# Keys, values and first queries projected together, over weight pieces of a quarter

### What is the reference?

```python
def rms_norm(x, g):
    return x * rsqrt(mean(x * x, -1) + EPS) * g

h = rms_norm(x, norm_g)                       # (4096, 1024)
q, k, v, z_a, u_b, z_b, g_a, g_b = split(h @ w_in)   # q 512, k 128, v 128, z_a 512, ...
attn = windowed_gqa(q, k, v, attn_sink) * silu(z_a)  # |t - s| <= 128, ALiBi, sink logit
pool = multiscale_pool(u_b, pool_w, pool_scale) * silu(z_b)
merged = sigmoid(g_a) * (attn @ w_branch_a) + sigmoid(g_b) * (pool @ w_branch_b)
out = rms_norm(x + merged @ w_out, final_norm_g)
```

### What does the change do?

The first query tile joins keys and values: k and v weights are loaded and split in quarters (128 x 256), q0 in halves, ten pieces in all, interleaved with the input slices. TensorE's order becomes k/v slice 0, 1, q0 slice 0, 1, k/v slice 2, then k/v slice k and q0 slice k-1. The squares are still summed as before, but ScalarE squares slices 4 to 7 after it has split the weights of q1, and the reduction moves from behind slice 0 of q1 to behind slice 3; the transposes of rstd move from behind slice 4 of q1 to behind slice 0 of q2. The load of q1's weights uses a buffer of the early pieces and so waits until all ten are split. Five loads of constants become one contiguous load and one of the final gain, both issued later. ScalarE scales the eight distance tables of the attention bias before it takes the high part of the sum of squares, not beside the second query tile; GpSimd masks the distances before it adds squares. The warm-up matmuls have 512, 512 and 512 columns in place of 512, 512, 128 and 128. ScalarE's early order follows the order of the loads.

```diff
-EARLY = 2
-CONSTANTS_AT = INDEX[("q", 3)]
-HALF = D // 2
+EARLY = 3
+EARLY_PIECES = (("k", 0), ("v", 0), ("q", 0), ("k", 1), ("v", 1), ("k", 2), ("v", 2), ("q", 1), ("k", 3), ("v", 3))
+EARLY_TILE = {"k": 0, "v": 1, "q": 2}
+EARLY_CHUNKS = {"k": 2, "v": 2, "q": 4}
+CONSTANTS_AT = INDEX[("za", 0)]
...
-        N_CONST = 5
+        N_CONST = 1
         N_MADE = 9
         def dense_index(t):
@@ -272,15 +277,22 @@
         def split_count(w):
-            return EARLY + w + 1
+            return len(EARLY_PIECES) + max(w - EARLY + 1, 0)
         def raw_count(w):
-            return 16 * (w // RAWS + 1 - (w % RAWS < EARLY))
-        def early(w, half):
-            cols = slice(half * HALF, (half + 1) * HALF)
+            return 16 * (w // RAWS)
+        def early_cols(piece):
+            n = EARLY_CHUNKS[piece[0]] * P
+            return slice(piece[1] * n, (piece[1] + 1) * n)
+        def early(piece):
+            w, cols = EARLY_TILE[piece[0]], early_cols(piece)
             return raw[:, w, cols], w_hi[:, w, cols], w_lo[:, w, cols]
+        def early_split(kind, k):
+            return EARLY_PIECES.index((kind, k // EARLY_CHUNKS[kind])) + 1
...
             def load_constants():
-                sp.dma_start(edges[:, :], edge_mask.to_broadcast([P, 2])).then_inc(const_in, 16)
-                sp.dma_start(sink[:, :], attn_sink.to_broadcast([P, NH])).then_inc(const_in, 16)
-                with nc.allow_non_contiguous_dma("512 values, once"):
-                    sp.dma_start(half_scale[:, :], pool_scale.rearrange("g p -> p g"))\
-                      .then_inc(const_in, 16)
-                sp.dma_start(recip[:, :, :, :].rearrange("p g s e -> p (g s e)"),
-                             edge_counts.to_broadcast([P, NG * 2 * EDGE])).then_inc(const_in, 16)
-                sp.dma_start(g_final[:, :], final_g.to_broadcast([P, D])).then_inc(const_in, 16)
-            for half in range(2):
-                for w in range(EARLY):
-                    load_early(w, half)
-                    load_input(EARLY * half + w)
-            for k in range(2 * EARLY, KD):
-                load_input(k)
-            load_weight(2)
+                sp.dma_start(const[:, :], consts).then_inc(const_in, 16)
+            def load_final_gain():
+                sp.dma_start(g_final[:, :], final_g.to_broadcast([P, D])).then_inc(final_in, 16)
+            load_early(("k", 0))
+            load_input(0)
+            load_early(("v", 0))
+            load_input(1)
+            load_early(("q", 0))
+            load_early(("k", 1))
+            load_early(("v", 1))
+            load_input(2)
+            load_input(3)
+            load_early(("k", 2))
+            load_early(("v", 2))
+            load_input(4)
+            load_early(("q", 1))
+            load_input(5)
+            load_early(("k", 3))
+            load_early(("v", 3))
+            load_input(6)
+            load_input(7)
             for w in range(RAWS, NW):
                 if w == CONSTANTS_AT:
                     load_constants()
+                if w == FINAL_GAIN_AT:
+                    load_final_gain()
...
-            pool.wait_ge(warmed, 1)
-            for k in range(1, KD // 2):
-                pool.wait_ge(squared, k + 1)
-                if k > 1:
-                    pool.wait_ge(summed_first, k - 1)
-                nc.gpsimd.tensor_tensor(ssq, square[0] if k == 1 else ssq, square[k],
-                                        ALU.add).then_inc(summed_first, 1)
             pool.wait_ge(dist_abs, 1)
             nc.gpsimd.affine_select(out=dist, in_=dist, compare_op=ALU.is_ge, fill=FAR,
                                     base=0, pattern=[[1, 3 * P]], channel_multiplier=-1)\
@@ -383,6 +395,15 @@
             nc.gpsimd.affine_select(out=dist, in_=dist, compare_op=ALU.is_ge, fill=FAR,
                                     base=2 * P, pattern=[[-1, 3 * P]], channel_multiplier=1)\
                      .then_inc(made, 1)
+            pool.wait_ge(warmed, 1)
+            for k in range(1, KD // 2):
+                pool.wait_ge(squared, k + 1)
+                if k > 1:
+                    pool.wait_ge(summed_first, k - 1)
+                nc.gpsimd.tensor_tensor(ssq, square[0] if k == 1 else ssq, square[k],
+                                        ALU.add).then_inc(summed_first, 1)
...
+            def scale_distances():
+                act.wait_ge(made, 7)
+                for hd in range(NH):
+                    ins = nc.scalar.activation(bias[:, hd, :], dist, ACT.Copy, scale=-(2.0 ** -(hd + 1)))
+                ins.then_inc(bias_scaled, 1)
             act.dma_start(g_col[:, :], norm_g_t).then_inc(gain_in, 16)
             act.wait_ge(made, 1)
             nc.scalar.activation(ones_r[:, :], ones[:, :], ACT.Copy).then_inc(ones_done, 1)
+            act.wait_ge(made, 5)
+            nc.scalar.activation(dist, dist, ACT.Abs).then_inc(dist_abs, 1)
             act.wait_ge(gain_in, 16)
             input_hi(0)
             act.wait_ge(split_hi, 1)
-            split_early(1, 0)
+            split_early(("v", 0))
             input_hi(1)
-            split_early(0, 1)
+            split_early(("q", 0))
+            split_early(("k", 1))
+            split_early(("v", 1))
             input_hi(2)
-            split_early(1, 1)
-            for k in range(3, KD):
-                input_hi(k)
-                input_square(k - 3)
-            split(2)
-            for k in range(KD - 3, KD):
+            input_hi(3)
+            input_square(0)
+            split_early(("k", 2))
+            split_early(("v", 2))
+            input_hi(4)
+            input_square(1)
+            split_early(("q", 1))
+            input_hi(5)
+            input_square(2)
+            split_early(("k", 3))
+            split_early(("v", 3))
+            input_hi(6)
+            input_square(3)
+            input_hi(7)
+            split(INDEX[("k", 0)] + AHEAD)
+            for k in range(4, KD):
                 input_square(k)
-            act.wait_ge(made, 5)
-            nc.scalar.activation(dist, dist, ACT.Abs).then_inc(dist_abs, 1)
+            scale_distances()
...
-            split(INDEX[("k", 0)] + AHEAD)
             sum_hi()
             split(INDEX[("v", 0)] + AHEAD)
             keep_rstd()
@@ -668,7 +701,6 @@
                 if j == 0:
                     key_hi()
                 if j == 1:
-                    scale_distances()
                     key_lo_both()
                 query_hi(j)
...
             nc.vector.memset(scratch[:, 0, :], 1.0).then_inc(warm, 1)
-            dve.wait_ge(early_in[0][0], 16)
-            nc.vector.tensor_copy(early(0, 0)[1], early(0, 0)[0]).then_inc(split_hi, 1)
+            dve.wait_ge(early_in[("k", 0)], 16)
+            nc.vector.tensor_copy(early(("k", 0))[1], early(("k", 0))[0]).then_inc(split_hi, 1)
             dve.wait_ge(gain_in, 16)
             input_lo(0)
-            split_early(0, 0)
-            split_early(1, 0)
+            split_early(("k", 0))
+            split_early(("v", 0))
             input_lo(1)
-            split_early(0, 1)
+            split_early(("q", 0))
+            split_early(("k", 1))
+            split_early(("v", 1))
             input_lo(2)
-            split_early(1, 1)
-            for k in range(3, KD):
-                input_lo(k)
-            split(2)
+            input_lo(3)
+            split_early(("k", 2))
+            split_early(("v", 2))
+            input_lo(4)
+            split_early(("q", 1))
+            input_lo(5)
+            split_early(("k", 3))
+            split_early(("v", 3))
+            input_lo(6)
+            input_lo(7)
+            split(INDEX[("k", 0)] + AHEAD)
...
-            def keys_and_values():
+            def head():
                 def own_and_halo(t, k, w_part, h_part, start, stop):
@@ -1098,22 +1139,34 @@
                                             stop=stop, skip_group_check=True)
                 tiles = (("k", 0), ("v", 0))
-                for k in range(KD):
-                    half, first = k * P // HALF, k * P % HALF == 0
+                def keys_and_values(k):
                     pe.wait_ge(h_hi_done, k + 1)
                     for t in tiles:
-                        if first:
-                            pe.wait_ge(split_hi, EARLY * half + INDEX[t] + 1)
+                        pe.wait_ge(split_hi, early_split(t[0], k))
                         own_and_halo(t, k, w_hi, h_hi, k == 0, False)
                     pe.wait_ge(h_lo_done, k + 1)
                     for t in tiles:
                         own_and_halo(t, k, w_hi, h_lo, False, False)
                     for t in tiles:
-                        if first:
-                            pe.wait_ge(split_lo, EARLY * half + INDEX[t] + 1)
+                        pe.wait_ge(split_lo, early_split(t[0], k))
                         ins = own_and_halo(t, k, w_lo, h_hi, False, k == KD - 1)
                         if k == KD - 1:
                             ins.then_inc(tile_done, 1)
```

(99 more changed lines are left out.)

### What did one profiled run look like?

The page is one execution under the profiler, slowest core; times in us unless marked ns, Lnnn a source line. Parts: engine busy times, 40 slices in busy tenths (PEclk is TensorE's granted clock), DMA queues, the critical chain, the costliest instruction groups (busy, mean ns, idle before and its releaser), DMA issues.

```text
span 342.8 us, 4196 instructions; the slowest of 8 cores (340.5 to 342.8 us)
## 1 busy us (share of the span) xinstructions
PE 332.8 (97%) x1596; PEld 276.1 (81%) x1596; DVE 208.2 (61%) x341; ACT 162.4 (47%) x290; POOL 52.9 (15%) x49
## 2 busy tenths in 40 slices
PE   7899999999999999999999999999999999999992
PEld 4787888889898998988788888888888888888881
DVE  3589567766788989986645535353535353712444
ACT  3594497345778978876533131313232232412222
POOL 1072111000206347164600000000000000000010
PEclk9999999999999999999999999999999999999997
DMA  7982222223010221203384351323232332340023
GB/s 190 272 279 69 115 73 115 67 77 110 8 44 19 64 70 61 71 20 90 107 240 166 115 184 61 125 65 120 70 116 77 109 100 85 118 129 0 32 93 122
DMA packets 12213, 34.67 MB, mean 101 GB/s; under 512 B 2336, under 2 KB 2848, under 8 KB 12192
## 3 DMA queue, kind: packets, MB, share of 16 engines
q1 hardware_dynamic: 11904, 34.12, 31.2%
q10 hardware_dynamic: 288, 0.27, 0.2%
HBM read 32.29 MB, written 2.10 MB: 100 GB/s over the span
## 4 chain that ended last, share of the span: by engine, by line
PE 87%; DMA 3%; DVE 3%; issue 2%; ACT 2%; SPq 1%; POOLq 0%; POOL 0%; ACTq 0%
PE bank L1061 25%; PE bank L1063 25%; PE bank L1062 25%; DMA arena_f<-in_x_t 3%; PE bank L1170 3%; DVE h_lo L729 2%; PE bank L1155 2%; PE bank L1157 2%; PE bank L1183 2%; PE bank L1182 2%; ACT h_hi L492 1%; SPq L307 0%; ACT u L504 0%; SPq L311 0%; DVE w_lo L723 0%
## 5 line engine op out<-in xcount | busy, mean ns | idle before, releaser
L1061 PE MATMUL bank<-h_hi,w_hi 128*128 128x512 f32 (+1 forms) x288 | 107.8, 374 | 0.4 <-DVE w_lo L723 0.4
L1063 PE MATMUL bank<-h_hi,w_lo 128*128 128x512 f32 (+1 forms) x288 | 106.7, 370 | 0.0
L1062 PE MATMUL bank<-h_lo,w_hi 128*128 128x512 f32 (+1 forms) x288 | 106.7, 370 | 0.0
L723 DVE TENSOR_TENSOR w_lo<-raw,w_hi 128x1024 fp32r<-128x1024 f32 (+1 forms) x52 | 61.7, 1194 | 47.3 <-ACT w_hi L487 47.3
L1061 PEld LDWEIGHTS bank<-h_hi,w_hi 128*128 128x128 f32 x288 | 54.3, 188 | 10.0 <-DVE w_lo L723 0.8
L1063 PEld LDWEIGHTS bank<-h_hi,w_lo 128*128 128x128 f32 x288 | 54.3, 189 | 9.9
L1062 PEld LDWEIGHTS bank<-h_lo,w_hi 128*128 128x128 f32 x288 | 54.3, 189 | 9.3
L487 ACT ACTIVATE w_hi<-raw 128x1024 fp32r<-128x1024 f32 (+1 forms) x52 | 50.9, 989 | 14.7 <-PE bank L1063 14.6
L590 ACT ACTIVATE arena_f<-arena_f 128x512 f32<-128x512 f32 x16 | 10.1, 632 | 45.5 <-DVE arena_f L824 45.5
L824 DVE TENSOR_TENSOR arena_f<-bank,rstd_row 128x512 f32<-128x512 f32 x26 | 17.8, 686 | 17.6 <-PE bank L1063 17.6
L474 POOL TENSOR_TENSOR y_rstd<-y_ms,minus_half 128x1 f32<-128x1 f32 x4 | 2.2, 550 | 165.0 <-DVE y_ms L960 165.0
(11 more groups left out here) (144 smaller groups left out, 511.4 us busy)
## 6 DMA issues: line engine op xcount, KB each, us to landing
raw<-in_w_in SPq DMA_DIRECT2D x32, 512.0 KB, 3.7
raw<-in_w_ab SPq DMA_DIRECT2D x8, 512.0 KB, 3.8
raw<-in_w_out SPq DMA_DIRECT2D x8, 512.0 KB, 3.7
arena_f<-in_x_t SPq DMA_DIRECT2D x8, 384.0 KB, 11.0
arena_f<-in_x SPq DMA_DIRECT2D x4, 512.0 KB, 5.0
out<-arena_f SPq DMA_DIRECT2D x6, 256.0 KB, 2.2
raw<-in_w_in SPq DMA_DIRECT2D x4, 256.0 KB, 5.8
g_final<-in_final_g SPq DMA_DIRECT2D x1, 512.0 KB, 7.0
```

Of the source, the lines that this page charges most:

```text
L723: nc.vector.tensor_tensor(w_lo[:, w % SPLITS, 0:n], raw[:, w % RAWS, 0:n], w_hi[:, w % SPLITS, 0:n].bitcast(F32), ALU.subtract).then_inc(s ...
L1061: nc.tensor.matmul(dst, a[0], b[0], start=start, stop=False)
L1062: nc.tensor.matmul(dst, a[0], b[1], start=False, stop=False)
L1063: return nc.tensor.matmul(dst, a[1], b[0], start=False, stop=stop)
```

### How long did it take before?

| what | value |
|---|---|
| time, median of three runs | 345.78 us |
| time of the profiled execution | 344.56 us |
| its span, slowest core (core 6) | 342.8 us (cores 340.5 to 342.8) |
| TensorE matmul busy | 332.8 us (97%), 1596 instructions |
| VectorE, ScalarE, GpSimd busy | 208.2, 162.4, 52.9 us |
| chain that ended last | PE 87%; DMA 3%; DVE 3%; issue 2%; ACT 2% |
| of it, by line | DMA arena_f<-in_x_t 3%; DVE h_lo L729 2%; ACT h_hi L492 1% |
| TensorE's waits, whole span | ident 1.6, h_hi 1.4, w_lo 0.4, h_lo 0.2 us |
| issue to landing, median | weight tile of 512 KB 3.7 us; input slice of 384 KB 11.0 us |

### What did the forecast say?

TensorE was taken to bound the kernel, busy 97% of the span. Terms: -2.1 (slice waits) + 0.3 (warm-up) + 0.7 (reduction wait) = -1.1 us, and a little more on some cores: 344.5 us, range 343.0 to 346.1.

### Did it help?

Run time went up by 1.9%.

The changed kernel takes 351.73 us (median of four runs, 351.51 to 352.04) beside 345.29 us for the kernel before, a ratio of 1.0187 with an interval of 1.0164 to 1.0210. The profiled execution has a span of 349.8 us on its slowest core, core 5.

The account below looks back on a forecast made before the run.

Parts of the forecast that it names:

- TensorE bounds the kernel and the end moves with the head: Whole kernel: TensorE is busy 97% of the span, so the end moves by its gain or loss in the first 35 us.
- Most of the 2.1 us lost among the slices come back: Key/value slices in the head: interleaved query work of 5.6 us recovers most of 2.1 us lost to late operands.
- The longer warm-up costs 0.3 us: Start of TensorE: 1536 warm-up columns end near 7.2 us, later than the first slice's old start at 6.84; 0.3 us lost.
- The early pieces are split near 22 us: Head: all ten early pieces are split near 22 us, and only then can the load of q1's weights start.
- the other side: Slower case: VectorE, slowed beside GpSimd's additions, ends early pieces 3 us later; reduction waits 3.7, time 347.3; slower had chance 0.11.
- The load lands 3.7 us after issue: Load of q1's weights in the head: it lands 3.7 us after its start near 22 us.
- The bias adds 3.4 us to the chain: ScalarE before the reduction: bias scaling of 3.40 us follows the four squares, and the reduction is ready near 35 us.
- The reduction waits 0.7 us, at worst 3.7: TensorE before the reduction of squares: waits about 0.7 us, or 3.7 us if VectorE ends the early pieces 3 us later.
- the worst case: Strongest way to slower: early pieces end 3 us later, the reduction waits 3.7 us, time 347.3 us; slower had chance 0.11.
- the 35 us forecast: Sum of squares: after q1's load, four squares and the bias scaling, the reduction is ready near 35 us.
- the 34 forecast: TensorE in the head: it comes to the reduction of squares near 34 us, as before the change.
- The transposes have cover, so nothing waits behind the reduction: Transposes behind the reduction: 3.5 us of cover for a chain of about 2.4 us.

### Why was the prediction wrong?

The main cause of the loss is that the load of q1's weights starts too late and holds up the sum of squares. It uses the buffer of an early piece and so is issued at 25.60 us, when VectorE has split the last of ten pieces, and its data can be split only at 30.93. On ScalarE the squares of slices 4 to 7 stand behind that split, so TensorE stands still before the reduction until 40.01 instead of going on at 36.19. With that one load issued early into an idle array, and every order left as changed, the kernel takes 345.7 us against 351.73, a ratio to the kernel before of 1.0013 instead of 1.0187.

- **TensorE bounds the kernel and the end moves with the head: right.** Behind the transposes the order is unchanged and the waits are too; the 7.0 us between the slowest spans all arise before 47.4 us (the second slice of q2 starts at 48.65 against 41.60).
- **Most of the 2.1 us lost among the slices come back: about half.** The end of q0 was reached 1.07 us sooner on the slowest core, but there by a faster first slice, while 2.5 us instead of 2.1 were lost among the later ones. With the old warm-up, beside the early load, the slowest core lost 0.95 us among them. The third slice still waits 0.7 us for its input, and the low parts of two late slices 0.6.
- **The longer warm-up costs 0.3 us: wrong in sign in the trace, nil in the time.** On the slowest core TensorE went from warm-up to first slice at 6.77 with no gap and ran it at full pace in 2.65 us, with a short wait in it, where it had taken 4.01. Put back to 1280 columns, beside the early load, it changed the ratio from 1.0013 to 1.0017: the lead is spent waiting for the third input slice.
- **The early pieces are split near 22 us: wrong, 25.6.** This is the term that failed first. While GpSimd adds squares (18.30 to 24.95), VectorE's low part of a slice takes 2.60 us instead of 1.02 and two quarter pieces 2.39 instead of 0.76. ScalarE was done with the last two pieces at 20.84, so at its usual pace VectorE would have ended near 21.6 (an estimate, 20.84 + 0.76). I had named this slowing and given it to the other side, though the trace of the kernel before showed it: three low parts took 7.06 us from 19.12 on, beside the same additions. The Trainium skill, SBUF — State Buffer, "SBUF: two separate sides", says that the two engines share a pair of ports which one of them holds for a whole instruction while the other is blocked. The trace agrees in that VectorE is slow only while the additions run (2.60 us against 1.02); who held what, no run here shows. Nor did a run move the additions: that they made the pieces late is read from the times alone.
- **The load lands 3.7 us after issue: wrong, 5.3.** Three tiles of 512 KB become free at the same moment and are issued together; my figure was the median of all weight loads, most of which go one by one. From 28 to 32 us the DMA engines were busy for 0.95 of the time, at 295 GB/s; that the sharing made the load slow is inferred.
- **The bias adds 3.4 us to the chain: wrong, under 1.** VectorE is adding the same squares meanwhile. With the bias alone put back the kernel took 352.8 us, no better.
- **No term for q1's own weights: they cost 1.04 us.** The same late load let q1 begin only at 33.30, where it could have begun at 32.26.
- **The reduction waits 0.7 us, at worst 3.7: it waits 3.7 to 3.8**, the figure of the worst case. In part that is luck: the sum was ready 5 us after the 35 us forecast, and TensorE came to it 2 us after the 34 forecast. That case was priced at 347.3 us, and 351.73 were measured. The price left out what follows: the stop brings TensorE's clock from 2.4 to 1.2 GHz (granted 0.57 and 0.58 in the next two stages of 4 us), and the work up to 47.38 takes 3.2 us more. With twelve idle matmuls in the stop the clock stayed full on seven of eight cores and the time was 350.35 us, 1.4 less. The Trainium skill, TensorE: Matmul & The Clock Gate, "What's actually happening", has exactly these two levels, set by how busy TensorE has been; the spacing of 0.43 against 0.23 us agrees.
- **The transposes have cover, so nothing waits behind the reduction: wrong.** I checked the chain to the transposes but not the slice of q2 put ahead of them. VectorE splits q2's weights behind the mean and the widening, so TensorE waits 1.4 us there as soon as the lower clock does not hide it. With that split moved ahead, beside the early load, the kernel took 344.41 us, ratio 0.9972. That is what the idea of the change is worth once one load and one order are mended. That it lies near the 344.5 forecast is no proof of the forecast's sum, as several of its terms were wrong.

What stays open: the gain with both mended is some 1 us, and I did not try whether the additions on GpSimd placed elsewhere would give more. A part of the wait for q2's weights comes from the early bias: GpSimd then works on it while VectorE widens rstd, which takes 1.41 us instead of 0.56; with the bias late the wait was 0.5 us.

### What carries over to other kernels?

When a tile is brought forward into an early stage, look at what its buffer was doing: the next load inherits the release of the last piece, and everything that stands behind the first use of that load, on each in-order engine, inherits the delay, though its own data are there. Price a stall of TensorE with what its clock does after it, and a late release with the load time of all that is released together. Before moving an engine's small work off a chain, see whether another engine is working in parallel at that time (here 3.4 us of bias cost less than 1), and where it is moved to, see what it lets a third engine start.

### What did the runs show of the hardware?

- After 3.8 us without a matmul TensorE went on at full pace for 0.5 us, then at 1.2 GHz from 40.5 to 47.4 us, though it was busy all that time; over the cores of that execution six to thirteen matmuls of 512 columns ran at the lower clock. With 2.8 us of matmuls in the gap it did not fall behind 0.85 us of idle time on one core, and did fall behind 0.88 us on another.
- The level in the first slice differed with the warm-up: in the kernel before, on its slowest core, 0.64 us for each pair of 512 and 256 columns until 10.85; with 1536 columns of warm-up, on the slowest core of the changed kernel, 0.35 us from the first pair on. Over all profiled cores the lower level held for five or more matmuls of the first slice on 12 of 16 with the short warm-up and on 5 of 56 with the long one, so both leave it to chance, the long one far less.
- VectorE was slower beside GpSimd's work: in the head 2.60 us against 1.02 for a low part, later 1.41 against 0.56 for the widening copy.
- A wait behind a stall can be hidden by the stall: q2's weights cost nothing in the changed kernel, and 1.4 us where the clock stayed full, the bias was early and VectorE's order was kept.
